# Cross-attention stage of a fused two-block transformer kernel: reordered VectorE, ScalarE and TensorE streams

**Profile.** One profiled execution on the slowest core, in us unless ns is written; L12 is line 12 of the kernel. 1 busy time (PEld: TensorE's weight loads), 2 busy tenths in 40 slices (PEclk: granted clock), 3 DMA queues, 4 the chain that ended last, 5 costly groups with the idle time before them and its releaser, 6 DMA issues.

```text
span 1173.1 us, 17156 instructions
## 1 busy us (share of the span) xinstructions
PE 1160.9 (99%) x7186; PEld 1038.5 (89%) x7186; DVE 815.7 (70%) x942; ACT 668.6 (57%) x816; POOL 15.5 (1%) x34
## 2 busy tenths in 40 slices
PE   8999999999999999999999999999999999999998
PEld 7878999998888899888899999999988889888886
DVE  7676777767656667776657758899987557777443
ACT  7554555777544445554435549899875335555332
POOL 0000000000000000000000000000000000000000
PEclk9999999999999999999999999999999999999999
DMA  8644445455756545567465636656566645555761
GB/s 309 224 144 123 150 140 167 149 184 167 233 191 207 194 145 179 180 193 238 161 200 179 215 119 198 189 170 180 163 199 232 202 156 162 175 182 182 223 206 37
DMA packets 173085, 212.55 MB, mean 181 GB/s; under 512 B 6845, under 2 KB 131137, under 8 KB 173009
## 3 DMA queue, kind: packets, MB, share of 16 engines
q1 hardware_dynamic: 169504, 200.30, 53.6%
q0 software_dynamic: 2784, 10.26, 2.6%
q10 hardware_dynamic: 720, 0.90, 0.3%
HBM read 210.35 MB, written 1.09 MB: 180 GB/s over the span
## 4 chain that ended last, share of the span: by engine, by line
PE 85%; DVE 10%; ACT 3%; issue 1%; DMA 1%; DVEq 0%; SPq 0%; ACTq 0%
PE ps L244 20%; PE ps L2412 20%; PE ps L360 13%; PE ps L2775 7%; PE ps L365 7%; PE ps L2045 5%; PE ps L2095 5%; PE ps L2369 4%; DVE w_lo L212 4%; DVE arena L1535 3%; PE ps L2248 2%; PE ps L2048 1%; ACT w_hi L206 1%; DVE arena L1871 1%; PE ps L2719 1%
## 5 line engine op out<-in xcount | busy, mean ns | idle before, releaser
L212 DVE TENSOR_TENSOR w_lo<-raw,w_hi 128x2048 fp32r<-128x2048 f32 x186 | 425.8, 2290 | 195.9 <-ACT w_hi L206 195.5
L206 ACT CAST w_hi<-raw 128x2048 fp32r<-128x2048 f32 x186 | 353.5, 1904 | 180.1 <-PE ps L2412 102.2
L244 PE MATMUL ps<-x_both,w_hi 128*128 128x256 f32 x1888 | 346.7, 286 | 0.0
L244 PEld LDWEIGHTS ps<-x_both,w_hi 128*128 128x128 f32 x1888 | 294.6, 191 | 3.7 <-issue 2.4
L244 PE MATMUL ps<-x_both,w_lo 128*128 128x256 f32 x944 | 266.9, 283 | 0.0
L2412 PE MATMUL ps<-w_hi,x_both 128*128 128x512 f32 x688 | 213.3, 391 | 0.0
L244 PEld LDWEIGHTS ps<-x_both,w_lo 128*128 128x128 f32 x944 | 180.7, 191 | 0.0
L360 PE MATMUL ps<-x_both,w_hi 128*128 128x512 f32 x656 | 157.3, 392 | 0.0
L2412 PEld LDWEIGHTS ps<-w_hi,x_both 128*128 128x128 f32 x688 | 128.6, 188 | 26.6 <-issue 0.2
L360 PEld LDWEIGHTS ps<-x_both,w_hi 128*128 128x128 f32 x656 | 120.6, 188 | 23.5
L2412 PE MATMUL ps<-w_lo,x_both 128*128 128x512 f32 x344 | 133.9, 389 | 0.0
(11 more groups left out here) (261 smaller groups left out, 1167.7 us busy)
## 6 DMA issues: line engine op xcount, KB each, us to landing
raw<-in_w_in SPq DMA_DIRECT2D x170, 512.0 KB, 4.7
raw<-in_w_ff SPq DMA_DIRECT2D x64, 512.0 KB, 4.5
raw<-in_w_up SPq DMA_DIRECT2D x32, 512.0 KB, 4.3
raw<-in_w_down SPq DMA_DIRECT2D x32, 512.0 KB, 4.7
raw<-in_w_mem_kv SPq DMA_DIRECT2D x16, 512.0 KB, 5.9
raw<-in_w_out SPq DMA_DIRECT2D x16, 512.0 KB, 4.1
raw<-in_w_ssm_proj SPq DMA_DIRECT2D x16, 512.0 KB, 4.8
raw<-in_w_x_proj SPq DMA_DIRECT2D x8, 512.0 KB, 4.4
```

The costliest lines, as they stand in the source:

```text
L206: nc.scalar.copy(w_hi[:, s], raw[:, s]).then_inc(S(f"w_hi{s}"), 1)
L212: nc.vector.tensor_tensor(w_lo[:, s], raw[:, s], w_hi[:, s].bitcast(FP32), ALU.subtract)\
L244: last = nc.tensor.matmul(dst, l, r, start=start and k == 0 and m == 0, stop=stop and k == nk - 1 and m == 2)
```

**Old kernel.**

| quantity | value |
|---|---|
| time, median of 3 runs | 1174.89 us (1174.74 to 1176.49) |
| profiled execution, its own time | 1174.89 us |
| span of its profile | 1173.1 us |
| TensorE matmul busy | 1160.9 us (99%) |
| VectorE busy | 815.7 us (70%) |
| ScalarE busy | 668.6 us (57%) |
| mean granted TensorE clock | 0.999 |
| HBM traffic over the span | 180 GB/s |

**Task.**

```python
def _cross_attention(q, mk, mv, gq, gk):
    dh = q.shape[-1]
    qn = _rmsnorm(q, gq)
    kn = _rmsnorm(mk, gk)
    logits = jnp.einsum('bhsd,bhmd->bhsm', qn, kn).astype(jnp.float32) * (dh ** -0.5)
    p = jax.nn.softmax(logits, axis=-1)
    return jnp.einsum('bhsm,bhmd->bhsd', p.astype(mv.dtype), mv)

# in first_block
h = _rmsnorm(x, g_mix[l])
z = h @ w_in[l]
(sb_q, sb_k, sb_v, ml_q, ml_k, ml_v, ml_o, ml_i, ml_f, x_q, gate_pre) = jnp.split(z, IN_SPLITS, axis=-1)
y_sb = _merge_heads(_stick_breaking(...))
hm = _mlstm(..., i_pre, f_pre)
kv = _rmsnorm(mem, g_mem[l]) @ w_mem_kv[l]
mem_k, mem_v = jnp.split(kv, 2, axis=-1)
y_x = _merge_heads(_cross_attention(...))
# then gated mixing of the three branches, the output projection and the MLP; the second block follows
```

**Change tried.** The order of calls in the three streams is changed; no computation is added or removed. ScalarE: the first `cross_squares` comes before `x_high(2)`; the squares of x come before the second `split()`, and `inv_rms(mem_col)` before `cross_inverse`. VectorE: a `split()` comes before `mean_terms(1)`, `folds(mix, 1)` before `cross_k(0)`; for head 1 both `cross_k` and both `x_normed` come before `cross_max` and `cross_weights` respectively; `cross_q(1, 1)` comes behind the `low` calls; for heads 2 and 3 a `split()` stands between `cross_max` and `cross_weights`; `gate_inputs` comes behind `cross_pT(3)` and `gate_rows` behind `cross_low(3)`. TensorE: the sums over tokens of x come one half-unit earlier, those of the memory one half-unit later; `cross_turn(1)` and `cross_values(1)` come one half-unit earlier, and `gate_sums` comes behind `cross_turn(3)`.

```diff
--- before.py
+++ after.py
@@ -709,21 +709,21 @@
             x_high(1)
             early(2, 0)
             early(2, 2)
+            cross_squares(0, "k", 0)
             x_high(2)
             x_high(3)
-            split()
-            cross_squares(0, "k", 0)
             cross_squares(0, "k", 1)
+            split()
+            for b in range(4):
+                square(mix, res, b)
+            split()
             act.wait_ge(S("eps"), 1)
             act.wait_ge(S("c_e"), 1)
+            inv_rms(mem_col, mem_sums, D)
             cross_inverse(0, "k")
-            split()
+
             cross_squares(0, "q", 0)
-            for b in range(4):
-                square(mix, res, b)
             cross_squares(0, "q", 1)
-            inv_rms(mem_col, mem_sums, D)
-
             split()
             act.wait_ge(S("in_ss"), 2)
             inv_rms(x_row, bank(4, T), D).then_inc(S("x_rs"), 1)
@@ -1360,26 +1360,6 @@
             def cross_low(h):
 
                 low(2 * h + YX, bank(6, 2, T), "y_hi", h + 1, "y_lo")
-
-            def gate_inputs():
-                for name in ("tab", "pcol_rest", "cst_in"):
-                    dve.wait_ge(S(name), 16)
-                dve.wait_ge(S("thin_z"), 1)
-                ts(g_zi, bank(7, T)[0:4], b_i, None, ALU.add)
-                chain(ts(g_zf, bank(7, T)[32:36], b_f, None, ALU.add))
-                tt(g_zi, g_zi, bank(7, T)[64:68], ALU.add)
-                tt(g_zf, g_zf, bank(7, T)[96:100], ALU.add).then_inc(S("thin_b"), 1)
-                dve.wait_ge(S("thin_b"), 1)
-
-            def gate_rows():
-                chain(V.memset(g_one, 1.0))
-                dve.wait_ge(S("thin_sp"), 1)
-                chain(stt(g_lf, g_zf, 0.0, g_lf, ALU.min, ALU.subtract))
-                chain(V.tensor_tensor_scan(g_bsum, g_one, g_lf, 0.0, ALU.mult, ALU.add))
-                chain(tt(g_arow, g_zi, g_bsum, ALU.subtract))
-                chain(V.tensor_tensor_scan(g_top, g_arow, g_arow, 0.0, ALU.max, ALU.max))
-                ts(g_out[:, 0], g_top, -1.0, None, ALU.mult)
-                stt(g_out[:, 1], g_bsum, -1.0, g_top, ALU.mult, ALU.subtract).then_inc(S("thin_rows"), 1)
 
             for u in range(SLOTS):
                 next(ahead)
@@ -1403,14 +1383,14 @@
             folds(cells(2048, KT, T), 0)
             x_low(2)
             x_low(3)
+            split()
             mean_terms(1, mem_sums, e_k, 1.0)
+            folds(mix, 1)
             split()
             for t in range(2):
                 cross_k(0, t)
-            split()
-            cross_q(0, 0)
-            folds(mix, 1)
-            cross_q(0, 1)
+            for t in range(2):
+                cross_q(0, t)
             mean_terms(2, x_sums, e_q, float(CW))
             split()
 
@@ -1430,28 +1410,28 @@
             cross_turned(1)
             split()
 
-            cross_k(1, 0)
+            for t in range(2):
+                cross_k(1, t)
             cross_max(1)
-            cross_k(1, 1)
             x_normed(2)
+            x_normed(3)
             cross_weights(1)
-            x_normed(3)
             split()
 
             cross_pT(1)
             cross_q(1, 0)
             split()
-            cross_q(1, 1)
             cross_low(1)
             for b in range(4):
                 low(H0 + 2 * b, mix[:, 2 * b:2 * b + 2], "xn_hi", b + 1, "xn_lo")
 
+            cross_q(1, 1)
             split()
             cross_turned(2)
 
             cross_max(2)
+            split()
             cross_weights(2)
-            split()
 
             cross_pT(2)
             split()
@@ -1462,19 +1442,41 @@
             split()
 
             cross_max(3)
-            gate_inputs()
+            evac(stick_unit(0, "k"), s_k)
+            split()
             cross_weights(3)
-            evac(stick_unit(0, "k"), s_k)
-            split()
             cross_pT(3)
-            gate_rows()
-            cross_low(3)
+
+            def gate_inputs():
...
+            def gate_rows():
...
 
             def gate_columns():
 
                 dve.wait_ge(S("thin_ct"), 1)
                 V.tensor_copy(acol, bank(7, 4, 4)[:, 0:2])
                 V.tensor_copy(m_em, bank(7, 4, 4)[:, 2:4]).then_inc(S("thin_col"), 1)
+
+            gate_inputs()
+            cross_low(3)
+            gate_rows()
+
 
             def diagonals(v, heads):
 
@@ -2190,14 +2192,13 @@
                 mm(bank(7, P), ones, ones)
             first_unit()
             cross_whole(0, "k", 1, mem_second, 2)
-            cross_half(0, "q", 0, 0, x_first, 4)
+            cross_whole(0, "q", 0, x_first, 4)
             token_sums(cells(2048, KT, T), 1).then_inc(S("in_ss"), 1)
-            cross_half(0, "q", 0, 1, x_first, 4)
             cross_whole(0, "q", 1, x_second, 6)
             cross_half(0, "v", 0, 0)
-            cross_half(0, "v", 0, 1)
             token_sums(mix, 2)
             mm(bank(4, T), ones, mix[:, 0]).then_inc(S("in_ss"), 1)
+            cross_half(0, "v", 0, 1)
             pe.wait_ge(S("ident"), 16)
             cross_turn_in(0)
             cross_half(0, "v", 1, 0)
@@ -2213,10 +2214,10 @@
             cross_half(1, "k", 1, 1)
             cross_logits(1)
             cross_whole(1, "q", 0)
+            cross_turn(1)
             cross_half(1, "q", 1, 0)
-            cross_turn(1)
+            cross_values(1)
             cross_half(1, "q", 1, 1)
-            cross_values(1)
             cross_half(1, "v", 0, 0)
             cross_turn_in(2)
             cross_half(1, "v", 0, 1)
@@ -2259,10 +2260,10 @@
             cross_turn_in(3)
             half(stick_unit(0, "k"), 1, H0)
             cross_logits(3)
-            gate_sums()
             stick_v(0, 0, 0)
             stick_v(0, 0, 1)
             cross_turn(3)
+            gate_sums()
 
 
             def stick_logits(j):
```

More of the change, by code:

```diff
@@ L711, in _ @@
             early(2, 2)
+            cross_squares(0, "k", 0)
             x_high(2)
             x_high(3)
+            cross_squares(0, "k", 1)
             split()
-            cross_squares(0, "k", 0)
-            cross_squares(0, "k", 1)
+            for b in range(4):
+                square(mix, res, b)
+            split()
             act.wait_ge(S("eps"), 1)
             act.wait_ge(S("c_e"), 1)
+            inv_rms(mem_col, mem_sums, D)
             cross_inverse(0, "k")
-            split()
             cross_squares(0, "q", 0)
-            for b in range(4):
-                square(mix, res, b)
             cross_squares(0, "q", 1)
-            inv_rms(mem_col, mem_sums, D)
             split()
@@ L1464, in _ @@
             cross_max(3)
-            gate_inputs()
-            cross_weights(3)
             evac(stick_unit(0, "k"), s_k)
             split()
+            cross_weights(3)
             cross_pT(3)
-            gate_rows()
-            cross_low(3)
+            def gate_inputs():
+                for name in ("tab", "pcol_rest", "cst_in"):
+                    dve.wait_ge(S(name), 16)
+                dve.wait_ge(S("thin_z"), 1)
+                ts(g_zi, bank(7, T)[0:4], b_i, None, ALU.add)
+                chain(ts(g_zf, bank(7, T)[32:36], b_f, None, ALU.add))
+                tt(g_zi, g_zi, bank(7, T)[64:68], ALU.add)
+                tt(g_zf, g_zf, bank(7, T)[96:100], ALU.add).then_inc(S("thin_b"), 1)
+                dve.wait_ge(S("thin_b"), 1)
+            def gate_rows():
+                chain(V.memset(g_one, 1.0))
+                dve.wait_ge(S("thin_sp"), 1)
+                chain(stt(g_lf, g_zf, 0.0, g_lf, ALU.min, ALU.subtract))
+                chain(V.tensor_tensor_scan(g_bsum, g_one, g_lf, 0.0, ALU.mult, ALU.add))
+                chain(tt(g_arow, g_zi, g_bsum, ALU.subtract))
+                chain(V.tensor_tensor_scan(g_top, g_arow, g_arow, 0.0, ALU.max, ALU.max))
+                ts(g_out[:, 0], g_top, -1.0, None, ALU.mult)
+                stt(g_out[:, 1], g_bsum, -1.0, g_top, ALU.mult, ALU.subtract).then_inc(S("thin_rows"), 1)
             def gate_columns():
```

**Forecast.** TensorE, busy 1160.9 of 1173.1 us, was taken to bound the kernel; waits of 3.1 + 1.7 + 2.1 + 0.8 + 0.5 = +8.2 us, a little less for overlaps, gave 1182.3 us, range 1177.5 to 1185.5.

**Outcome.** Slower: a run takes 1.2% more time than it did.

| | before | after |
|---|---|---|
| time, median (range) | 1175.69 us (1174.74 to 1176.60) | 1190.16 us (1187.06 to 1191.65) |
| ratio | | 1.0119, 95% interval 1.0097 to 1.0143 |
| profiled execution, its own time | 1174.89 us | 1191.44 us |
| span of its profile | 1173.1 us | 1189.6 us |
| TensorE busy | 1160.9 us | 1168.0 us |

The kernel became 14.5 us slower; 1182.3 us had been forecast, at most 1185.5. The four times of before lie in two groups, 1174.7 to 1174.9 and 1176.5 to 1176.6 us, and its median between them; counted from the lower group the loss is some 15 us. TensorE executes the same 7186 matmuls in both, yet is busy for 7.1 us more. VectorE does the same work in the same time.

A forecast was written before the change was run, and what follows sets the result against it.

The forecast's parts named there:

- overlaps: Across the whole kernel, some of the added waits were expected to coincide and take a little off the +8.2 us sum.
- The direction, and where the time is decided: Whole kernel: TensorE busy 1160.9 of 1173.1 us, at most about 2.5 us to win; chance of slower 0.88.
- Softmax weights of heads 2 and 3 behind a split: At the transposes of heads 2 and 3, TensorE waits for weights that end later: +3.1 and +1.7 us.
- Gate rows behind the last low part: Before stick_sums: 3.2 us of gate rows move later, so the next split and stick_sums come later: +2.1 us.
- Head 1: Middle: 1.7 us wait goes; transposes of head 1 wait 0.9 us, of head 2 1.6 us: +0.8 us.
- The start: ScalarE's first split ends about 3 us later: 0.9 us at second q unit, less 0.4 at first logits: +0.5 us.
- The clock: TensorE's clock behind its waits: the prediction had no term for it and counted nothing.

The follow-up runs named there:

- The start alone: Kernel before with only the new order of ScalarE, VectorE and TensorE up to the first copies of k and q: 1177.92 us, ratio 1.0027.

**Why the prediction had the direction right and the size wrong.**

The main cause of the 14.5 us is that the new order places a weight split of 2.3 us, or the gate rows of 3.2 us, in VectorE's stream in front of work that TensorE, 99% busy, asks for at once. In the profiled execution TensorE's waits there sum up to 12.0 us against 2.6 us before, 9.4 us more. Behind three of the waits the clock fell to half, which cost 5.9 us in that execution; with the three waits filled with products whose results nobody uses, so that the clock stayed at 1.00, the whole change came out 10.6 us over the kernel before instead of 14.5. The forecast was 1182.3 us: 8.2 us of waits, less 0.8 us for overlaps.

- **The direction, and where the time is decided.** The prediction said that TensorE bounds the kernel, that at most about 2.5 us could be won, and that whatever delays its operands is paid in full. That held: the matmuls are the same, and the loss lies in TensorE's waits and its clock.
- **Softmax weights of heads 2 and 3 behind a split: forecast +3.1 and +1.7 us.** Right as waits. TensorE waited 2.91 and 1.86 us, and with these two moves alone (and the gate sums and gate inputs moved with them) the kernel took 1180.96 us, 5.8 us more. The reading that gave it: a VectorE split can't start before ScalarE's cast of the same unit ends, and that cast ended at 90.39 us, just when TensorE wanted the transposes of head 2 (90.40), and at 111.04, 1.4 us before it would want those of head 3.
- **Gate rows behind the last low part: forecast +2.1 us.** Right as a wait: 0.54 us became 2.65. But the term was short by the clock. With this move alone the kernel took 1179.88 us, 4.8 us more, while its one execution at a mean clock of 0.999 took 1176.85. Part of the 4.8 us is a fall in the first units, which the move doesn't touch.
- **Head 1: forecast +0.8 us.** Too high: it foresaw 0.9 us at the transposes of head 1 and 1.6 us at those of head 2, and they waited 0.51 and 0.95 us. With 0.24 us at the values of head 1, in place of one wait of 1.67 us, nothing is left, and this part alone took 1175.39 us, 0.4 us more, which is not clear of the noise.
- **The start: forecast +0.5 us. This step failed.** It foresaw small waits for the weights of a q unit (forecast as 0.9 us, measured twice 0.21 us) and overlooked that the first v half-unit writes the PSUM bank that k held. VectorE empties that bank with `cross_k`, which the change puts behind a second split; it finished at 34.2 us where TensorE was ready 2.42 us earlier. The start alone took 1177.92 us, 2.8 us more; with the two k copies ahead of that split again it took 1175.93, 1.0 us more, and the 2.4 us wait was gone, as the copies ended 2.3 us earlier (TensorE came some 1.5 us late in that profile, which hides at most 0.4 us of a wait). The prediction had followed the inputs of each matmul and not what the matmul overwrites.
- **The clock. This step was missing.** The prediction priced every wait at its own length and put the clock at nothing; this is the larger of the two misses. Even with the filled waits the kernel took 1185.76 us, just above the stated range, so the clock isn't the whole of the miss. The kernel before runs at a granted clock of 1.00 from 129 to 137 us; in the answering stretch after, 143 to 151 us, it is 0.57, and 0.50, that is 1.2 GHz, from 146 to 148. What TensorE did before each fall was a wait of 2.4 to 2.9 us. The Trainium skill, "TensorE: Matmul & The Clock Gate", section "Part 1: The HAM clock gate", has the same two levels, 2.4 GHz when busy and 1.2 GHz after idleness; the trace agrees on the levels. But the same waits don't always bring a fall: with the start alone the wait of 2.42 us was followed by a clock of 1.00, with the weights of heads 2 and 3 alone one of 2.91 us was too. Nor does the length alone decide: in front of the first real matmuls a wait of 1.91 us (start with the k copies first) and one of 2.05 us (gate rows alone) were followed by half clock, while 2.49 us in the kernel before and 2.59 us in the kernel after were not. So the clock term is a chance and not a constant, and it also makes the time after spread over 4.6 us (1187.06 at a mean clock of 0.997, 1190.06 to 1191.65 at 0.993 or 0.994).
- **A small term: gaps cost more than they show.** Within a stream a 512-wide matmul starts every 0.23 us, while the profile shows each as 0.39 us long (eight take 1.98 us). The last one before a wait is shown as busy for its full length, so each new wait hides about 0.16 us more; six more waits make 1.0 us. The Trainium skill, "TensorE: Matmul & The Clock Gate", section "Step-by-step: what each phase is for", says why: the drain of one matmul overlaps the next in a stream, and an isolated one can't hide it. The trace agrees, with 0.16 us, though the ends of matmuls in it are modelled.

The account of the profiled execution: 9.4 us of longer waits + 1.0 us of hidden ends + 5.9 us of clock = 16.3 us, of the 16.5 by which the span grew. The prediction had 8.2 us for the waits, which with their ends came to 10.4, and nothing for the clock. The 0.8 us that it took off for overlaps did not appear: measured one by one, the four parts of the change cost 13.8 us together. Not settled is what decides whether the clock falls behind a given wait; no run here varied the moment of one wait by itself.

**What to carry to other kernels.**

When one engine is busy 99% of the time and another feeds it in a fixed order, moving a long instruction ahead of a short one can cost the whole length of the long one plus whatever that instruction waits for itself, less the time that the busy engine has to spare; look at what released it in the old trace. For each consumer, list both the operands that it reads and the bank that it overwrites, because the emptying of a bank is as much an input as the data. Expect that a wait of TensorE can cost more than it lasts: here waits of 1.9 to 2.9 us were followed by half clock in some executions and not in others, which cost 1.5 to 2.8 us more each time, and cheap products in the three longest gaps took 3.9 us off the excess. And a single profile shows one such outcome: compare several execution times before a part is called free of it.

**What the runs showed of the hardware.**

- Waits of only 2.42, 2.91 and 2.65 us were each followed by half clock in one execution, while waits of 2.42 and 2.91 us at the same places in other kernels were followed by full clock. In front of the first real matmuls waits of 1.91 and 2.05 us were followed by half clock, and longer ones of 2.49 and 2.59 us were not.
- The profile shows a 512-wide matmul as 389 ns long at full clock and up to 628 ns at half; eight in a row took 2.11 us at full clock and 3.36 us with half clock.
- The kernel before has two groups of times, 1174.7 to 1175.4 us at a mean clock of 0.999 or 1.000 and 1176.2 to 1176.9 at 0.997 or 0.998. With the gate rows late, where the first units are those of before, the profile shows where a loss of this size can lie: a clock of 0.63 from 8 to 12 us, right behind the wait for the first weights. No profile of the kernel before in its upper group was kept. The mean clock alone doesn't sort the groups: with the start alone two executions at 0.997 took 1177.8 and 1177.9 us, like those at 0.999.
- Products put into three waits of TensorE kept the clock at 1.00 in the stretches behind them, and the four execution times lay within 0.2 us, against 4.6 us with the same waits left empty.
